# Turning the delta heads' values and keys off TensorE: VectorE blocks and a way through DRAM

## The chip, the cores and the metric

The kernel runs on the 8 cores of one Trainium2 chip. Every core computes its own 128 of the 1024 prompt tokens and one of the 8 sample rows; the cores do not talk to each other, and each recomputes the keys, values and the delta rule's state for all tokens ahead of its own. The time is device microseconds of the slowest core. A core has TensorE (PE, matrix products into PSUM), VectorE (DVE), ScalarE (ACT), GpSimd (POOL) and SyncE (SP), which here only issues transfers.

## The reference, cut to what matters

One decoder layer: a normed input is projected (`w_in`) for two groups of heads, a softmax attention with forget gates (FoX, 8 heads of 64) and a gated delta rule (GDN, 4 heads of 128), then `w_out`, a gated feed-forward part with a short convolution, and a norm. For the delta heads:

```python
qkv_c = jax.nn.silu(causal_depthwise_conv(qkv, gdn_ctx, w_gdn_conv)[0])
cq, ck = l2_normalize(cq), l2_normalize(ck)
a_mat = jnp.where(strict, bc[..., :, None] * kk * decay, 0.0)
rhs = jnp.concatenate([vc * bc[..., None], kc * (bc * jnp.exp(gcum))[..., None]], axis=-1)
sol = lax.linalg.triangular_solve(a_mat + jnp.eye(c), rhs, left_side=True, lower=True, unit_diagonal=True)
k_dec = kc * jnp.exp(gcum[..., -1:] - gcum)[..., None]
def step(s, xs):
    v_new = u_i - jnp.einsum('bhcd,bhde->bhce', w_i, s)
    o = jnp.einsum('bhcd,bhde->bhce', qd_i, s) + jnp.einsum('bhij,bhje->bhie', qk_i, v_new)
    s = s * gl_i[..., None, None] + jnp.einsum('bhcd,bhce->bhde', kd_i, v_new)
    return s, o
```

The kernel takes chunks of 128 tokens: 8 blocks for the 1024 tokens. The `k_dec` product of the last line is a sum over tokens, so it needs keys and `v_new` with tokens on the partitions; `v_new` is made from values that have tokens on the partitions, times beta.

## The kernel before, in words

The projection gives every tile with features on the 128 partitions and tokens along the row. Its 28 units stand in the list `TILES`: for the delta heads keys and values (`gk`, `gv`, units 0 to 13) and for FoX keys and values (`fk` 0 to 3 are units 15, 17, 19 and 21, `fv` 0 to 3 units 23, 25, 26 and 27), with narrow units of the core's own tokens (`gq`, `gz`, `fq`) between them. A wide unit is 3 groups of 342 tokens by 8 feature tiles by 3 products, since weights and inputs are split into a high and a low part. ScalarE makes the high part (`split`, two wide units ahead: it waits until the unit before last is projected and until the weights have come), GpSimd the low part (`low_parts`). The groups use 4 banks of PSUM in turn, so PE waits for VectorE's evacuation of the group four before. A ring of 4 slots holds the weights; SP loads them in the order of the units and runs through one list in which the other transfers stand too, so a wait in that list holds back all that follows.

A `gk` or `gv` tile is evacuated into `ext` (`conv_out`), gets its first tap from ScalarE and three more from VectorE (`taps`), then SiLU; keys are squared, summed over features by PE (`key_sums`), and scaled by VectorE (`k_scaled`). During the `fk` tiles PE makes the coupled products of a head (`coupled`), VectorE the matrix `a_t`, and SP carries its diagonal 32x32 blocks through DRAM into the layout of the solve (`blocks_transfer`, a pair of heads at a time, each a store in 4 transfers and a load). GpSimd solves them in three parts (`solve_steps`), each behind the low half of a unit's weights: units 25, 26 and 27. The result goes through DRAM into `inv_t` (`mixer_transfers`).

PE turns the values (`turn_gdn_values`, after `gk` 2, `gk` 3, `fk` 0 and `fk` 2) into PSUM, and ScalarE copies them back, scaled by beta (`vg_ready`). The keys are turned by PE in the row stage that follows the projections (`turn_chunks`, head 0 in two halves), where FoX attention, the sample row and the rest of the inverse are done; VectorE scales them on the way out of PSUM with the decay KD (`scaled_half`) into `k_dec`. Then comes the chain over the 8 blocks, the output projection and the feed-forward part.

The chain, per block and head: PE makes `inv_t` times the right side, ScalarE copies it out negated into `v_new`, PE multiplies `k_dec` by it, VectorE updates the state.

Of the kernel before, what the change touches and what calls it, by code (L numbers as in the profile page):

```python
# [22 lines left out]
P = 128  # L23
# [5 lines left out]
NG = 3  # L29
# [78 lines left out]
TURNED_AFTER = {("gk", 2): 0, ("gk", 3): 1, ("fk", 0): 2, ("fk", 2): 3}  # L108
# [97 lines left out]
ROW_PE = ("q_all", "halo_s", "halo_turn", "self_s", "turn_k0a", "turn_k0b", "turn_k1", "turn_k2", "max_turn", "turn_k3", "max_all", "sum_all", "values", "dec_sk", "dec_turn",  # L206
          "dec_pv", "outer", "dec_o", "o_sum0", "o_sum1")
ROW_ACT = ("q_all", "halo_exp", "halo_pt", "halo_cols", "exp", "rows", "o_sq", "o_std0", "o_std1")
ROW_DVE = ("halo_max", "halo_inv", "self_s", "keys0a", "keys0b", "scored", "keys1", "keys2", "biased", "max", "keys3", "below", "sums", "inverse", "masked", "delta", "dec_mix",
# [6 lines left out]
def program(nc, t):  # L216
# [8 lines left out]
    with stack:  # L225
# [6 lines left out]
        def const(name):  # L232
# [111 lines left out]
        a_dram = nc.dram_tensor("a_scratch", [2, 2 * NBLK, NB, BASE, BASE], F32, kind="Internal").ap()  # L344
        x_dram = nc.dram_tensor("x_scratch", [P, BASE, BASE], F32, kind="Internal").ap()
# [22 lines left out]
            "vf_out", "vf_turned", "vf_ready", "vg_turned", "vg_ready", "own_done", "late_ready", "own_decay", "own_products", "forget_hi", "forget_lo", "forget_ready", "q_rows_zero", "q_rows_ready", "forget_twice",  # L368
# [99 lines left out]
        def _(sp):  # L468
# [7 lines left out]
            def mixer_transfers():  # L476
# [13 lines left out]
                sp.dma_start(t["g_tail"], g_tail[:]).then_inc(S["stored"], 16)  # L490

# [22 lines left out]
            for u in range(2, UNITS):  # L514
# [17 lines left out]
                if u == RING - 1:  # L532
# [127 lines left out]
        def _(pe):  # L660
# [65 lines left out]
            def turn_gdn_values(h):  # L726
                pe.wait_ge(S["silu_done"], 2 * h + 2)
                for c in range(NBLK):
                    mm = pe.transpose(ps[:, 5 + c // 4, (c % 4) * P:(c % 4 + 1) * P], v_gdn[h][:, c * P:(c + 1) * P], ident)
                mm.then_inc(S["vg_turned"], 1)  # L730

# [8 lines left out]
            def coupled(h):  # L740
# [9 lines left out]
                if h % 2:  # L750
                    pe.wait_ge(S["vg_ready"], GH - 1 + h // 2)
                elif h:
# [23 lines left out]
            for u in range(2, len(TILES)):  # L776
# [14 lines left out]
                for head in KEY_SUMS_AFTER.get((kind, h), ()):  # L791
# [4 lines left out]
                    if head >= 2:  # L796
                        pe.wait_ge(S["vg_ready"], head - 1)
                    key_sums(head)
                if (kind, h) in TURNED_AFTER:
                    head = TURNED_AFTER[kind, h]  # L800
                    pe.wait_ge(S["k_rstd"], sums_read(min(head + 1, GH - 1)))
                    if head == GH - 1:
                        pe.wait_ge(S["q_rstd"], sums_read(0))
                    if kind == "fk":
                        coupled_read(h)
                    turn_gdn_values(head)
                if (kind, h) == ("fk", 1):
                    coupled_read(1)
                    pe.wait_ge(S["vg_ready"], GH - 1)
# [5 lines left out]
                if kind == "fv" and h:  # L815
                    if h == 1:
                        pe.wait_ge(S["vg_ready"], GH)
# [16 lines left out]
            pe.wait_ge(S["vg_ready"], GH)  # L834
# [110 lines left out]
            def below_waits(lev, h):  # L945

                if (lev, h) == (0, 0):
                    pe.wait_ge(x_loaded, 16 * NB)
                    pe.wait_ge(n_loaded, NB - 1)
                    row_need(row_dve, "keys0b")  # L950
                if lev:
# [4 lines left out]
                    if h == 1:  # L956
                        row_need(row_dve, "keys2")
# [65 lines left out]
            row_need(row_dve, "self_s")  # L1023
            done(turn_chunks(7, k_gdn[0], range(NBLK // 2)))
# [1071 lines left out]
```

## Time and profile before

| | |
|---|---|
| time, median of 3 runs | 494.69 us (494.28 to 495.05) |
| profiled execution | 495.89 us; span of its slowest core 494.1 us |
| PE busy / VectorE / ScalarE / GpSimd | 96% / 52% / 40% / 23% |
| transfers | 68.96 MB, mean 140 GB/s |
| chain that ended last | PE 85%, ACT 5%, DVE 3%, DMA 2% |

The span is from the first to the last instruction of the slowest core; the profiled execution's own time is 1.8 us longer. Busy time of PE counts matmuls that overlap, so 96% is not a distance to its peak; it says that PE seldom stands still. Projections last until some 257 us, the row stage until 316, the chain until 353, and the feed-forward part, all PE, from 362 to 487.

### The profile page before, as it was taken

The numbers are of one execution on the slowest core, as the hardware profiler recorded it, in microseconds if no ns is written. First come the engines' busy times: TensorE is split into PE (matmuls) and PEld (weight loads), VectorE is DVE, ScalarE is ACT, GpSimd is POOL, SyncE is SP. The second block draws the span as 40 slices with busy tenths as digits, with TensorE's granted clock in tenths as the row PEclk, the third lists the DMA queues.
The fourth block names the chain that finished last, engine by engine and source line by source line (L and its number), as shares of the span: only waits on it lengthen the run. The fifth ranks groups of instructions, "written<-read, shape, count | busy, mean of one in ns | idle before, by whom it ended". The sixth has DMA issues, their size and how long they took to land.

```text
span 494.1 us, 9676 instructions; the slowest of 8 cores (489.7 to 494.1 us)
## 1 busy us (share of the span) xinstructions
PE 473.3 (96%) x3911; PEld 448.1 (91%) x3911; DVE 258.1 (52%) x628; ACT 197.1 (40%) x348; POOL 113.4 (23%) x165
## 2 busy tenths in 40 slices
PE   7999997999999999999999999899999999999994
PEld 7888986999989999999996688888999999999994
DVE  3778889557786223212313668466447666662002
ACT  4897984646696342101104645433132110002101
POOL 1002203034244211167876170000020000000000
PEclk9899998999999999999998999899999999999998
DMA  7981212022220242220016400349589999896701
GB/s 191 320 237 44 66 65 85 1 86 86 86 85 2 86 114 100 29 101 2 1 47 108 171 3 23 153 146 321 176 306 304 329 299 288 293 298 226 260 1 43
DMA packets 29196, 68.96 MB, mean 140 GB/s; under 512 B 11240, under 2 KB 13680, under 8 KB 28768
## 3 DMA queue, kind: packets, MB, share of 16 engines
q1 hardware_dynamic: 28400, 63.84, 41.3%
q0 software_dynamic: 320, 4.23, 2.3%
q8 instruction: 31, 0.51, 0.4%
q10 hardware_dynamic: 432, 0.28, 0.2%
q14 instruction: 13, 0.11, 0.1%
HBM read 65.62 MB, written 2.72 MB: 138 GB/s over the span
## 4 chain that ended last, share of the span: by engine, by line
PE 85%; ACT 5%; DVE 3%; DMA 2%; issue 1%; DVEq 1%; ACTq 1%; POOL 1%; SPq 0%
PE ps L1167 16%; PE ps L193 11%; PE ps L194 11%; PE ps L195 11%; PE ps L1186 8%; PE ps L681 3%; PE ps L1100 2%; PE ps L1119 2%; DMA k_fox<-in_x 2%; PE ps L1134 2%; PE ps L884 2%; PE ps L899 2%; PE ps L713 1%; PE ps L918 1%; PE ps L759 1%
## 5 line engine op out<-in xcount | busy, mean ns | idle before, releaser
L193 PE MATMUL ps<-x_hi,w_hi 128*128 128x342 f32 x384 | 127.7, 333 | 7.1 <-DVE ext L1515 3.5
L194 PE MATMUL ps<-x_lo,w_hi 128*128 128x342 f32 x384 | 123.9, 323 | 0.0
L195 PE MATMUL ps<-x_hi,w_lo 128*128 128x342 f32 x384 | 123.7, 322 | 0.0
L193 PEld LDWEIGHTS ps<-x_hi,w_hi 128*128 128x128 f32 x384 | 73.3, 191 | 10.5 <-DVE ext L1515 3.7
L1167 PE MATMUL ps<-h_ffn,dense_ring 128*128 128x131 f32 (+1 forms) x704 | 79.4, 275 | 0.0
L1167 PEld LDWEIGHTS ps<-h_ffn,dense_ring 128*128 128x128 f32 x704 | 79.2, 191 | 0.0
L194 PEld LDWEIGHTS ps<-x_lo,w_hi 128*128 128x128 f32 x384 | 73.4, 191 | 0.6
L195 PEld LDWEIGHTS ps<-x_hi,w_lo 128*128 128x128 f32 x384 | 73.4, 191 | 0.0
L563 POOL TENSOR_TENSOR w_lo<-ring,w_hi 128x1024 fp32r<-128x1024 f32 x14 | 35.2, 2515 | 156.5 <-ACT w_hi L1197 156.5
L1553 DVE SCALAR_TENSOR_TENSOR kv_gdn<-ext,gconv,kv_gdn 128x1028 f32<-128x1028 f32 x24 | 42.3, 1761 | 10.0 <-ACT kv_gdn L1197 8.8
L1186 PE MATMUL ps<-f_act,dense_ring 128*128 128x129 f32 x352 | 40.0, 274 | 0.0
L1186 PEld LDWEIGHTS ps<-f_act,dense_ring 128*128 128x128 f32 x352 | 39.6, 191 | 0.0
L1515 DVE TENSOR_TENSOR ext<-ps,rstd 128x342 f32<-128x342 f32 (+2 forms) x44 | 17.9, 442 | 40.1 <-PE ps L195 38.2
L1197 ACT ACTIVATE w_hi<-ring 128x1024 fp32r<-128x1024 f32 (+1 forms) x17 | 17.0, 1002 | 47.8 <-PE ps L195 47.1
L1477 ACT ACTIVATE f_conv<-f_conv 128x131 f32<-128x131 f32 x22 | 6.9, 313 | 67.2 <-DVE f_conv L1977 67.2
L681 PE MATMUL ps<-v_fox,ring 128*128 128x134 f32 x192 | 24.0, 277 | 0.0
L1515 DVE TENSOR_TENSOR k_fox<-ps,rstd 128x342 f32<-128x342 f32 (+2 forms) x20 | 7.6, 396 | 31.2 <-PE ps L195 29.3
L681 PEld LDWEIGHTS ps<-v_fox,ring 128*128 128x128 f32 x192 | 23.2, 189 | 0.4 <-issue 0.3
L1990 DVE TENSOR_TENSOR x_mid<-x_mid,ps 128x129 f32<-128x129 f32 x8 | 2.3, 290 | 36.9 <-PE ps L1186 36.9
L655 POOL COPY f_tail<-f_ext 128x2 f32<-128x2 f32 x22 | 4.1, 186 | 69.4 <-DVE f_ext L1972 69.4
L1977 DVE SCALAR_TENSOR_TENSOR f_conv<-f_ext,fconv,f_conv 128x131 f32<-128x131 f32 x44 | 15.6, 356 | 3.4 <-issue 0.2
L1934 DVE SCALAR_TENSOR_TENSOR state<-state,small,ps 128x128 f32<-128x128 f32 x32 | 9.8, 344 | 13.4 <-PE ps L1134 13.3
(318 smaller groups left out, 746.1 us busy)
## 6 DMA issues: line engine op xcount, KB each, us to landing
dense_ring<-in_units SPq DMA_DIRECT2D x70, 512.0 KB, 6.0
ring<-in_units SPq DMA_DIRECT2D x31, 512.0 KB, 5.0
k_fox<-in_x SPq DMA_DIRECT2D x4, 342.0 KB, 7.7
v_fox<-in_x SPq DMA_DIRECT2D x2, 684.0 KB, 13.9
owned<-in_x SPq DMA_DIRECT2D x1, 1368.0 KB, 17.8
consts<-in_consts SPq DMA_DIRECT2D x1, 588.5 KB, 12.7
v_fox<-in_x_own SPq DMA_DIRECT2D x1, 536.0 KB, 21.7
probs<-in_x_own SPq DMA_DIRECT2D x1, 524.0 KB, 18.4
```

The source lines that it names most:

```text
L193: pe.matmul(out, w_hi, a_hi, start=first, stop=False)
L194: pe.matmul(out, w_hi, a_lo, start=False, stop=False)
L195: return pe.matmul(out, w_lo, a_hi, start=False, stop=last)
L563: pool.tensor_tensor(w_lo[:, wi % 2], slot(WIDE_UNITS[wi]), w_hi[:, wi % 2].bitcast(F32), ALU.subtract).then_inc(S["w_lo_ready"], 1)
L681: mm = pe.matmul(out[:, 0:OWNC], slot(key)[:, k], h_own[:, k], start=k == 0, stop=k == KC - 1)
L884: pe.matmul(ps[:, 2 * s + hf], q_fox[rows, p, own_queries], k_fox[rows, p, keys], start=hf == 0, stop=False, skip_group_check=hf == 1)
L1167: mm = pe.matmul(ps[:, 2 * (f % 2) + y, 0:cols.stop - cols.start], slot(u)[:, k], h_ffn[:, k, cols], start=k == 0, stop=k == KC - 1)
L1186: mm = pe.matmul(ps[:, 5 + n % 2, 0:OUTC], slot(U_DOWN + i // KC)[:, i % KC], f_act[:, f], start=f == 0, stop=f == FT - 1)
L1197: return act.activation(out, in_, ACT.Copy, scale=scale)
L1515: return dve.tensor_tensor(out, in_, rstd[0:rows, cols], ALU.mult)
L1553: ins = dve.scalar_tensor_tensor(out=dst, in0=ext[:, n % 2, i:i + CONV], scalar=gconv[:, gdn_channel(u), i:i + 1], in1=dst, op0=ALU.mult, ...
L1977: ins = dve.scalar_tensor_tensor(out=y, in0=e[:, i:i + FCONV], scalar=fconv[:, f, i:i + 1], in1=y, op0=ALU.mult, op1=ALU.add)
```

## The change

The values and keys of a delta head are turned in 32x32 blocks by VectorE (two transposes of 128x1024 in each `fk` tile, into `turned`), stored to DRAM by SP in 8 transfers that put each block in its turned place, and loaded back: the values after each head into `v_gdn`, the keys of all heads at once into `k_dec`, after the projections. PE's turns and VectorE's scaling of the keys are gone. ScalarE scales the values by beta in place, later (`SCALED_AFTER`). The decay KD, with its sign turned, is the scale of the chain's copy into `v_scaled`, which takes the place of `v_new` in the `k_dec` product; the last two blocks still need `v_new` itself, so there ScalarE makes two copies. Two groups of unit 5 are evacuated ahead of unit 3's taps (`out_early`), and ScalarE starts with a copy of one column. Several waits of PE on `vg_ready` go.

```diff
-TURNED_AFTER = {("gk", 2): 0, ("gk", 3): 1, ("fk", 0): 2, ("fk", 2): 3}
+SCALED_AFTER = {("fk", 3): 0, ("fv", 0): 1, ("fv", 1): 2, ("fv", 2): 3}
+STORED_AT = {TILES.index(("fk", h)) + RING: h for h in range(GH)}
...
+        v_dram, k_dram = (nc.dram_tensor(n, [GH, P, SEQ], F32, kind="Internal").ap() for n in ("v_scratch", "k_scratch"))
+        turned = v_flat[:, GH * QCONV + 64:GH * QCONV + 64 + 2 * SEQ].rearrange("p (a n) -> p a n", a=2)
+        v_scaled = zb[:, 0].rearrange("p (h e) -> p h e", h=GH)
...
+                sp.dma_start(k_dec[:], k_dram.rearrange("h p n -> p h n")).then_inc(S["heads_loaded"], 16)
...
+            def head_transfer(h):
+                sp.wait_ge(S["head_turned"], 2 * (h + 1))
+                for i, dram in enumerate((v_dram, k_dram)):
+                    for b in range(NB):
+                        found = turned[b * BASE:(b + 1) * BASE, i].rearrange("i (c a j) -> i c a j", c=NBLK, a=NB)
+                        place = dram[h].rearrange("(a i) (c b j) -> b i c a j", a=NB, b=NB, c=NBLK)[b]
+                        sp.dma_start(place, found).then_inc(S["head_stored"], 16)
+
+            def values_load(h):
+                sp.wait_ge(S["head_stored"], 16 * 2 * NB * (h + 1))
+                sp.dma_start(v_gdn[h][:, 0:SEQ], v_dram[h]).then_inc(S["heads_loaded"], 16)
...
+                if u in STORED_AT:
+                    head_transfer(STORED_AT[u])
+                if u - 1 in STORED_AT:
+                    values_load(STORED_AT[u - 1])
                 if u in BLOCKS_AFTER:
                     blocks_transfer(BLOCKS_AFTER.index(u))
...
-                    if head >= 2:
-                        pe.wait_ge(S["vg_ready"], head - 1)
...
-                if (kind, h) in TURNED_AFTER:
-                    head = TURNED_AFTER[kind, h]
...
-                    turn_gdn_values(head)
...
-            done(turn_chunks(7, k_gdn[0], range(NBLK // 2)))
...
-            done(turn_chunks(7, k_gdn[0], range(NBLK // 2, NBLK)))
...
-            done(turn_chunks(0, k_gdn[1]))
...
-            done(turn_chunks(2, k_gdn[2]))
...
-            done(turn_chunks(4, k_gdn[3]))
...
+            pe.wait_ge(S["vg_ready"], GH)
+            pe.wait_ge(S["heads_loaded"], 16 * (GH + 1))
...
-                    pe.matmul(chain_bank(h, ADDED), k_dec[:, h, cols], v_new[:, h], start=True, stop=True).then_inc(sc_done, 1)
+                    pe.matmul(chain_bank(h, ADDED), k_dec[:, h, cols], v_scaled[:, h], start=True, stop=True).then_inc(sc_done, 1)
...
+            copy(rstd[:, 0:1], params[:, 0:1])
...
+                if j == 0:
+                    act.wait_ge(S["head_stored"], 16 * 2 * NB * GH)
...
+                if (kind, h) in SCALED_AFTER:
+                    head = SCALED_AFTER[kind, h]
+                    act.wait_ge(S["heads_loaded"], 16 * (head + 1))
                     for c in range(NBLK):
-                        ins = copy(v_gdn[head][:, c * P:(c + 1) * P], two[:, 5 * 512 + c * P:5 * 512 + (c + 1) * P], small[:, BETA, head, c:c + 1])
+                        ins = copy(v_gdn[head][:, c * P:(c + 1) * P], v_gdn[head][:, c * P:(c + 1) * P], small[:, BETA, head, c:c + 1])
...
-                    copy(v_new[:, h], chain_bank(h, VN), -1.0).then_inc(vn_out, 1)
+                    if c >= NBLK - 2:
+                        copy(v_new[:, h], chain_bank(h, VN), -1.0)
+                    copy(v_scaled[:, h], chain_bank(h, VN), small[:, KD, h, c:c + 1]).then_inc(vn_out, 1)
...
-            out_early = {1: NG, 3: NG}
+            out_early = {1: NG, 3: NG, 5: 2}
...
+                        if u == 3:
+                            conv_out(5, 3, 0)
+                            conv_out(5, 3, 1)
...
+                    if h:
+                        dve.wait_ge(S["head_stored"], 16 * 2 * NB * h)
+                    dve.wait_ge(S["silu_done"], 2 * h + 2)
+                    for i, src in enumerate((v_gdn[h], k_gdn[h])):
+                        dve.transpose(turned[:, i], src[:, 0:SEQ]).then_inc(S["head_turned"], 1)
```

## Rows read from the trace of the kernel before

**Rows 1.** The page, busy time, share and instructions of each engine.
```profile
PE 473.3 (96%) x3911; PEld 448.1 (91%) x3911; DVE 258.1 (52%) x628; ACT 197.1 (40%) x348; POOL 113.4 (23%) x165
```
**Rows 2.** Waits of PE, 45 to 257: total us, times, longest.
```profile
PE ps L193 <- DVE ext L1515: 3.5, 1, 3.5
...
PE ps L713 <- issue: 0.7, 1, 0.7
```
**Rows 3.** Stretches: us, busy of PE, PEld, DVE, ACT, POOL; PE clock, DMA share, GB/s.
```profile
81.60:85.00 3.40, 3.40 (x14) 3.40 (x14) 2.56 (x9) 2.99 (x3) 0.83 (x1) 0.53 0.05 20
173.00:189.40 16.40, 16.40 (x113) 16.16 (x112) 4.32 (x8) 6.01 (x7) 2.37 (x1) 1.00 0.36 97
179.00:181.00 2.00, 2.00 (x16) 1.92 (x15) 1.23 (x3) 0.00 (x0) 0.00 (x0) 1.00 0.95 344
204.70:207.20 2.50, 2.50 (x22) 2.50 (x20) 1.14 (x2) 1.06 (x1) 0.10 (x1) 1.00 0.73 105
```
**Rows 4.** Timeline of VectorE around unit 3's taps: start, us, line, operation, idle before.
```profile
72.15 5.99 DVE L1553 SCALAR_TENSOR_TENSOR kv_gdn<-ext,gconv,kv_gdn 128x1028 f32<-128x1028 f32 x3 [1.82 <-ACT kv_gdn L1197]
...
80.10 1.41 DVE L1515 TENSOR_TENSOR ext<-ps,rstd 128x342 f32<-128x342 f32 x4
```
**Rows 5.** Timeline of PE, first product of unit 7.
```profile
80.66 0.43 PE L193 MATMUL ps<-x_hi,w_hi 128*128 128x342 f32 x1 [3.54 <-DVE ext L1515]
```
**Rows 6.** Timeline of ScalarE: head 1's square; unit 21's split and q's logs.
```profile
80.27 1.06 ACT L1326 ACTIVATE k_fox<-kv_gdn 128x1028 f32<-128x1028 f32 x1 [1.04 <-DVE kv_gdn L1696]
...
173.32 1.06 ACT L1197 ACTIVATE w_hi<-ring 128x1024 fp32r<-128x1024 f32 x1 [6.92 <-PE ps L195]
...
175.69 0.68 ACT L1229 ACTIVATE v_fox<-ps 128x268 f32<-128x268 f32 x2
```
**Rows 7.** Groups by line and shape: busy us, mean ns, idle before.
```profile
L1197 ACT ACTIVATE u_v<-ps 128x128 f32<-128x128 f32 x32 | 8.4, 277 | 20.8 <-PE ps L1119 20.6
...
L856 PE MATMUL ps<-consts,kv_gdn 128*128 128x128 f32 x32 | 4.5, 279 | 0.0
...
L729 PE MATMUL ps<-consts,kv_gdn 128*128 128x128 f32 x32 | 4.2, 273 | 0.2 <-issue 0.2
...
L1831 DVE STREAM_TRANSPOSE inv_n<-inv_t 32x1024 f32<-32x1024 f32 x3 | 3.7, 1231 | 0.1
```
**Rows 8.** Timeline of PE: coupled products, turns and first own units behind tiles.
```profile
179.56 0.62 PE L755 MATMUL ps<-row_parts,row_of_head 128*128 128x512 f32 x2
...
189.38 1.04 PE L729 MATMUL ps<-consts,kv_gdn 128*128 128x128 f32 x8
...
205.71 2.00 PE L681 MATMUL ps<-v_fox,ring 128*128 128x134 f32 x16
...
231.96 1.03 PE L737 MATMUL ps<-consts,ext 128*128 128x128 f32 x8
...
256.33 1.04 PE L737 MATMUL ps<-consts,ext 128*128 128x128 f32 x8
...
287.40 0.66 PE L856 MATMUL ps<-consts,kv_gdn 128*128 128x128 f32 x4
```
**Rows 9.** Timeline of SP: block stores and load, the inverse's store and loads.
```profile
203.93 1.93 SPq L498 DMA_DIRECT2D a_scratch<-a_t  x4
207.46 0.46 SPq L500 DMA_DIRECT2D owned<-a_scratch  x1
...
256.77 0.33 SPq L478 DMA_DIRECT2D x_scratch<-owned  x1
...
259.66 2.50 SPq L485 DMA_DIRECT2D inv_t<-x_scratch  x4
```
**Rows 10.** Timeline of GpSimd: start of the solve, unit 26's low half.
```profile
211.95 0.16 POOL L593 MEMSET owned<- 128x32 f32 x1 [2.47 <-DMA owned<-a_scratch]
...
220.22 2.38 POOL L563 TENSOR_TENSOR w_lo<-ring,w_hi 128x1024 fp32r<-128x1024 f32 x1 [1.01 <-ACT w_hi L1197]
```
**Rows 11.** Timeline of VectorE: the inverse's first reader.
```profile
277.96 2.49 DVE L1831 STREAM_TRANSPOSE inv_n<-inv_t 32x1024 f32<-32x1024 f32 x2
```

More of the change, by code:

```diff
@@ L205 @@
 POOL_STEPS = ("less_row0", "less_row1", "less_row2", "less_row3", "inverse_zero", "q_dec", "self", "past", "n_zero")
-ROW_PE = ("q_all", "halo_s", "halo_turn", "self_s", "turn_k0a", "turn_k0b", "turn_k1", "turn_k2", "max_turn", "turn_k3", "max_all", "sum_all", "values", "dec_sk", "dec_turn",
+ROW_PE = ("q_all", "halo_s", "halo_turn", "self_s", "max_turn", "max_all", "sum_all", "values", "dec_sk", "dec_turn",
           "dec_pv", "outer", "dec_o", "o_sum0", "o_sum1")
 ROW_ACT = ("q_all", "halo_exp", "halo_pt", "halo_cols", "exp", "rows", "o_sq", "o_std0", "o_std1")
-ROW_DVE = ("halo_max", "halo_inv", "self_s", "keys0a", "keys0b", "scored", "keys1", "keys2", "biased", "max", "keys3", "below", "sums", "inverse", "masked", "delta", "dec_mix",
+ROW_DVE = ("halo_max", "halo_inv", "self_s", "scored", "biased", "max", "below", "sums", "inverse", "masked", "delta", "dec_mix",
            "state", "dec_o", "weighed")
@@ L367, in program @@
             "k_rstd", "k_scaled", "q_ext_ready", "q_tap", "q_conv", "q_squared", "q_summed", "q_rstd", "q_scaled", "z_out", "z_ready",
-            "vf_out", "vf_turned", "vf_ready", "vg_turned", "vg_ready", "own_done", "late_ready", "own_decay", "own_products", "forget_hi", "forget_lo", "forget_ready", "q_rows_zero", "q_rows_ready", "forget_twice",
+            "vf_out", "vf_turned", "vf_ready", "head_turned", "head_stored", "heads_loaded", "vg_ready", "own_done", "late_ready", "own_decay", "own_products", "forget_hi", "forget_lo", "forget_ready", "q_rows_zero", "q_rows_ready", "forget_twice",
             "state_zero", "logf_in", "k_in", "v_in", "k_weighed", "scored", "max_ready", "exp_ready", "sum_inverted", "p_turned", "pt_act", "pv_done",
@@ L724, in turn_gates @@
                 pe.matmul(ps[:, 7, P:P + GROWS], ones[0:GROWS], gate_mag[:, 0:GROWS], start=True, stop=True).then_inc(S["gates_turned"], 1)
[L726 to L730, printed above, removed]
             def turn_values(j, b=5):
@@ L749, in coupled @@
                     pe.wait_ge(a_dve[last[1]].sem, a_dve[last[1]].at("a", last[0]))
-                if h % 2:
-                    pe.wait_ge(S["vg_ready"], GH - 1 + h // 2)
-                elif h:
+                if h == 2:
                     pe.wait_ge(S["q_rstd"], sums_read(0))
@@ L816, in _ @@
                     if h == 1:
-                        pe.wait_ge(S["vg_ready"], GH)
                         coupled_read(GH - 1)
@@ L833, in _ @@
             pe.wait_ge(S["z_ready"], 1)
-            pe.wait_ge(S["vg_ready"], GH)
             own_cols, rows_a = slice(SEQ - OWNP, SEQ), slice(R_A, R_A + 32)
@@ L949, in below_waits @@
                     pe.wait_ge(n_loaded, NB - 1)
-                    row_need(row_dve, "keys0b")
+                    row_need(row_dve, "self_s")
                 if lev:
@@ L1698, in _ @@
                         dve.wait_ge(S["small_exp"], 1)
+                        dve.tensor_scalar(small[:, KD], small[:, KD], -1.0, None, ALU.mult)
                         dve.scalar_tensor_tensor(out=small[:, KB], in0=small[:, BETA], scalar=-1.0, in1=small[:, EG], op0=ALU.mult, op1=ALU.mult).then_inc(S["small_ready"], 1)
@@ L1811, in inverse_sums @@
                 step(dve.reciprocal(per_head[:, 2], per_head[:, 2]))
-            def scaled_half(h, hf, b, name):
-                row_need(row_pe, name)
-                factor = small[:, KD, h, 4 * hf:4 * hf + 4].unsqueeze(2).broadcast_to([P, 4, P])
-                return dve.tensor_tensor(half(k_dec[:, h], hf), bank(b, 0), factor, ALU.mult)
-            def scaled_keys(h, b):
-                scaled_half(h, 0, b, f"turn_k{h}")
-                step(scaled_half(h, 1, b + 1, f"turn_k{h}"))
             def blocks_turned(b):
```

19 lines of the change are left out of this document (1 added, 18 removed).

## The prediction

> **What bounds the kernel now.** I read the busy shares first, then the waits of TensorE (PE) in the projection stage, then the stretch around its one large wait, then the engines and the queue that feed PE there. PE is busy for 96% of the span [rows 1], so what leaves PE's list in a stretch where it never waits comes off the end. From 45 to 257 us it waited for VectorE 3.5 us, once, and a further 0.7 us with no releaser named [rows 2]. The 3.5 us lie before unit 7: its bank is free when VectorE has evacuated unit 5's first group, and VectorE first does unit 3's taps and head 0's scaling and comes to that evacuation at 80.10 [rows 4]. Behind the wait, from 81.6 to 85, the granted clock was 0.53, the 1.2 GHz level [rows 3]: 3.4 us at about half speed, 1.6 us lost.
>
> **Early evacuation.** Unit 5's first two groups are now evacuated ahead of unit 3's taps. VectorE is idle for 1.8 us there [rows 4] and the groups are done; two evacuations of 0.45 us fit, so the taps start no later. PE then starts unit 7 at 77.1 instead of 80.66 [rows 5]. After one group of 3.8 us it meets the key sums of head 1, which need ScalarE's square, 80.27 to 81.3 [rows 6]: a wait of 0.45. Saved: 3.5 + 1.6 - 0.45 = 4.65. Upper bound 5.1. Lower bound 2.15: the evacuations push the taps back by their 0.9, PE waits 1.35 there and the clock falls again.
>
> **Turns taken from PE.** Four heads of values, 8 transposes each: line 729, x32, 4.2 us busy [rows 7], of which a group holds the path some 0.9; 3.7 together. The 0.7 us without a releaser is a wait for `vg_ready` ahead of the key sums of head 3, which the diff deletes: 0.7. The keys' turns (line 856, x32, 4.5 us [rows 7]) lie in the row stage. The two half turns, as at 287.40 [rows 8], stand ahead of matmuls whose data was ready: 1.2 us together. The other three fill time in which PE waits for a small copy, and give nothing. VectorE's scaling of the keys goes too, under PE's work: 0. Since the solve ends later (below) and the page gather starts behind it, I take 0.7 for the stage, bounds 0 and 4.5.
>
> **VectorE's new work.** Eight transposes of 128x1024. The nearest row is 32x1024 at 1.23 us [rows 7]. I take 1.23, as the columns are the same: 2.5 us per `fk` tile. Upper bound four times that, 9.9, if it goes by partitions. VectorE is busy 4.3 of 16.4 us of such a tile [rows 3], so PE is not held by either, but at the bound each head's stores start 7.4 us later.
>
> **ScalarE.** The 32 copies that scale the values are moved, not removed; ScalarE is busy 6.0 of 16.4 us in a tile [rows 3]: 0, and 2 us a head if that cover is gone. In the chain the decay rides on a copy of the same shape. In the last two blocks each head has a second copy, 0.28 us [rows 7]: PE waits for the first head's and the others overlap, 0.55 for both blocks, bounds 0.3 and 2.2. The early copy moves a table load ahead of the inputs, but the first projection ends on the last piece of x: 0.
>
> **The stores, where the change can lose.** Each head sends values and keys, 1.05 MB, to DRAM in 8 transfers of 128-byte runs. The nearest thing in the trace is the block stores of line 498: the same runs from SBUF to DRAM, 4 x 64 KB. In 204.7 to 207.2 they moved at 105 GB/s with the queues 0.73 busy, so 144 when full, against 344 GB/s for weights [rows 3]. A head takes 7.3 us. Its runs lie 4 KB apart, the blocks' 128 bytes. Lower bound 5.2 us, 8 issues at 0.63 to 0.65 (the four of line 485 took 2.50 [rows 9]); upper bound double, 14.6. I take 7.3.
>
> They go through SP's queue, which now stops for `head_turned` and a unit later for `head_stored`, with weights and block transfers behind. Count from PE's end of `fk` 2 (T2, 189.4 before) and of `fk` 3 (T, 205.7); without the turn T is T2 + 15.4 [rows 8]. *Head 2:* evacuation and transposes to T2 + 3.2, first data 0.9 later (line 498 issues at 203.93, its data begins near 204.8), stores to 11.4, the first pair's block stores (1.8) to 13.2, receipt 0.5. Behind them blocks, units 24 and 25 and turned values, 1.83 MB at 344 GB/s, end at T2 + 19.9 = T + 4.5. *Head 3:* data from T + 4.5 to 11.8, the second pair's blocks to 13.6, receipt 14.1. Loading the blocks until GpSimd (POOL) goes on took 4.5 us (207.46 to 211.95 [rows 9, 10]): T + 18.6, where it was T + 6.2. **GpSimd starts the solve 12.4 us late.**
>
> What is late next: the solve's first part took 7.3 us and only behind it does GpSimd make the low half of unit 26's weights, 2.4 us [rows 10]; with 0.3 to PE, T + 28.6. PE wants that unit at T + 27.2 (205.71 to 231.96, and a turn [rows 8]). Stall 1.4, and 1.6 more if the clock falls as behind the other wait: **3.0**, bounds 0 and 17 (double stores). PE's last projection then ends at T + 53.5 and the solve, 43.5 us of work (211.95 to 256.8 less its waits), at T + 62: 8.6 us after PE, where it was 0.4 [rows 8 to 10]. The inverse's store and loads were issued in 5.4 us [rows 9] and land perhaps 4.5 on, so it is there 18.5 us after PE's end; VectorE first reads it 21.5 after (277.96 [rows 11]). Covered, by 3 us.
>
> Unit 21 comes later too. Head 0 is stored 11.9 us after `fk` 0, the unit lands 5 later, and ScalarE's split, table load and logs take 3.05 (173.32 to 176.37 [rows 6]): 20.0, where PE's coupled products of `fk` 2 want the result at 21.9 (15.4 and 179.56 less 173.1 [rows 8]). Covered, by 1.9.
>
> **Sum.** -4.65 - 3.7 - 0.7 + 3.0 - 0.7 + 0.55 = -6.2 on the profiled execution's 495.89 (span 494.1): 489.7. The median of the runs shown is 494.69, so 488.5.
>
> **Rivals.**
> 1. *The stores are slow: slower than before.* For it: no row has runs 4 KB apart. Against it: the 144 GB/s. With s us per head the stall at unit 26 grows by 2(s - 7.3), as two heads lie in its path, and above 9.2 PE waits s - 9.2 at `fk` 2. It eats 6.2 us at s = 10.0, 105 GB/s. At 14.6 it costs 14.6 + 5.4 more: 508.5.
> 2. *All is covered.* Stores at their issue rate, 5.2 us, bring the blocks at T + 14.4 and unit 26's low half at T + 24.4: no stall, 485.5. For it: issues of 0.48 us each at line 498 [rows 9].
> 3. *The late solve eats the row stage.* The inverse, the 2 MB of keys and the page gather share the queues; if one comes 3 us after its reader, 3 are given back: 491.5. For it: only 3 us of cover.
> 4. *The early wait only moves* to the key sums, the lower bound above: 491.0.
> 5. *A strided store is another thing altogether*, at a tenth of 144 GB/s: 73 us a head, four in a row 292, from 153; unit 26 would start near 460 instead of 227 and the kernel end near 720. Against it: the block stores are strided too and reached 144.
>
> The Trainium skill, in "VectorE: DVE Perf Modes", section The three transpose paths, warns of this: a plain DMA copy that transposes by access-pattern strides is 19 times slower than the crossbar's when the innermost destination stride is large. By it a head would take an estimated 58 us (1.05 MB at 344 GB/s, times 19) and the kernel end near 665. The block stores do not agree with such a factor: 344 to 144 is 2.4.
>
> **How the numbers follow.** Chances: forecast 0.43 (its own range 486.5 to 490.5), rival 1 0.22, rival 2 0.16, rival 3 0.13, rival 4 0.05, rival 5 0.01. About 0.2%, 1 us, is what a measurement of this kernel can tell from no change. Faster by more than that: the forecast, rivals 2 and 4, and 0.11 of rival 3, 0.75. Within it: 0.02 of rival 3 and 0.03 of rival 1, 0.05. Slower: the rest, 0.20. The range runs from rival 2 with another 1 us of the row stage, 484.5, over rivals 3 and 4 into the first third of rival 1, 496.5; left out is some 0.17 above and little below.
>
> **What would show it.** Right: unit 7 starts near 77 and the wait for the key sums after it is under 0.5; the new transposes take 1.2 us; a head's stores last 7 to 8 us from first data; GpSimd's memset of the blocks comes 18 to 19 us after `fk` 3; PE waits 1 to 2 us for GpSimd before unit 26 with a lower clock behind it, and not at the coupled products of `fk` 2; the last projection ends 6 us earlier than 256.3. Wrong: stores above 9 us a head, a wait at `fk` 2, or PE idle in the row stage for the inverse or the pages.

## The result, and the profile after

The changed kernel takes 507.68 us (median of 4 runs, 505.91 to 508.44), the kernel before 494.67 beside it: a ratio of 1.0259, 95% interval 1.0238 to 1.0281, slower. The forecast was 488.5, with a range to 496.5: 19 us too low. On another chip the ratio was 1.0198 (1.0110 to 1.0286). On the last two chips one die ran at a lower clock in every run, of the kernel before too, so there the ratio is that of the slowest core of the other die (cores 0 to 3), called "die" below.

First the busy shares, then the waits of PE from 45 to 257 in the profile of the changed kernel, to be held against [rows 1, 2]. (The line numbers of the two kernels differ a little: 194 to 196 are the projections' products, 768 the first product of a head's coupled products, 734 the key sums.)

```profile
PE 472.9 (94%) x3847; PEld 447.4 (89%) x3847; DVE 260.8 (52%) x629; ACT 200.5 (40%) x357; POOL 113.7 (23%) x165
...
PE ps L194 <- POOL w_lo L584: 5.4, 1, 5.4
PE ps L768 <- ACT v_fox L1223: 3.5, 1, 3.5
PE ps L734 <- ACT k_fox L1323: 0.6, 1, 0.6
```

PE is busy for as long as before, with 64 products fewer, since the granted clock is lower (mean 0.966, before 0.983), and it stands still 11 us longer in the span. The early wait of 3.5 us and the 0.7 without a releaser are gone, as forecast. Two others took their place: 3.5 at the coupled products of `fk` 2, and 5.4 ahead of unit 26. All eight cores have both, 1.9 to 3.6 and 4.2 to 6.2 us. Waits of the rest of the span:

```profile
PE ps L981 <- DVE zb L1834: 3.1, 2, 2.4
PE ps L964 <- issue: 2.4, 1, 2.4
PE ps L981 <- ACT zb L1191: 1.6, 3, 0.7
```

The page's chain of what ended last also names who was late: PE has 48% of it, where it had 85% before, and the gather of cached keys, GpSimd's solve and a load of weights are in it. Some of its long pieces in order of time (start, us, what; `issue` is time for which the chain names no releaser, and GpSimd's own row further down has 11.30 us there as a wait for the load of the blocks):

```profile
162.44 6.92 DMA ring<-in_units
...
200.86 6.59 DMA ring<-in_units
208.61 2.39 POOL w_lo L584
211.00 11.28 issue
229.64 2.34 POOL w_lo L584
...
279.07 17.05 DMA ring<-in_cache_k,row_of
296.19 2.37 POOL ring L661
```

SP's queue, head 0's stores and the second pair's blocks behind head 3's, against [rows 9]:

```profile
150.99 3.13 SPq L503 DMA_DIRECT2D v_scratch<-v_fox  x4
154.16 3.60 SPq L503 DMA_DIRECT2D k_scratch<-v_fox  x4
157.81 1.00 SPq L544 DMA_DIRECT2D ring<-in_units  x1
162.06 0.34 SPq L507 DMA_DIRECT2D kv_gdn<-v_scratch  x1
162.44 0.43 SPq L544 DMA_DIRECT2D ring<-in_units  x1
...
202.47 5.48 SPq L503 DMA_DIRECT2D v_scratch<-v_fox  x4
207.99 4.16 SPq L503 DMA_DIRECT2D k_scratch<-v_fox  x4
212.24 2.77 SPq L515 DMA_DIRECT2D a_scratch<-a_t  x4
218.41 0.49 SPq L517 DMA_DIRECT2D owned<-a_scratch  x1
```

A head is stored 11.1 us after the first issue (150.99 to 162.06), where the forecast's terms make 8.7. Unit 21, whose load follows at 162.44, so reaches ScalarE late; its split and q's logs, against [rows 6]:

```profile
169.38 1.06 ACT L1191 ACTIVATE w_hi<-ring 128x1024 fp32r<-128x1024 f32 x1 [13.66 <-DMA ring<-in_units]
...
171.75 0.68 ACT L1223 ACTIVATE v_fox<-ps 128x268 f32<-128x268 f32 x2
```

GpSimd: start of the solve, unit 26's low half [rows 10], then the gather of pages and the weighing of the cached keys:

```profile
222.30 0.16 POOL L614 MEMSET owned<- 128x32 f32 x1 [11.30 <-DMA owned<-a_scratch]
...
229.64 2.34 POOL L584 TENSOR_TENSOR w_lo<-ring,w_hi 128x1024 fp32r<-128x1024 f32 x1
...
279.07 0.99 POOL L629 DMA_INDIRECT ring<-in_cache_k,row_of  x1 [0.46 <-issue]
...
296.19 9.29 POOL L661 TENSOR_TENSOR ring<-ring,v_sum 128x1024 f32<-128x1024 f32 x4 [13.81 <-DMA ring<-in_cache_k,row_of]
```

In the kernel before, the gather was issued 8.8 us earlier, and what the weighing waited for was not the gather but a transpose of VectorE:

```profile
270.24 0.99 POOL L608 DMA_INDIRECT ring<-in_cache_k,row_of  x1 [0.46 <-issue]
...
285.84 9.35 POOL L640 TENSOR_TENSOR ring<-ring,v_sum 128x1024 f32<-128x1024 f32 x4 [12.29 <-DVE inv_n L1831]
```

VectorE after the change reads the weighed keys, and copies that PE needs stand behind that read:

```profile
291.23 0.41 DVE L1834 COPY zb<-ps 128x256 f32<-128x256 f32 x1
298.58 1.22 DVE L1785 TENSOR_REDUCE s_dec<-ring 128x16 f32<-128x1024 f32 x1 [6.93 <-POOL ring L661]
...
300.28 0.42 DVE L1834 COPY zb<-ps 128x256 f32<-128x256 f32 x1
```

VectorE idles 6.93 us here, and PE behind it. What the clock adds is in the stretches behind the waits (columns as in [rows 3]):

```profile
171.60:177.00 5.40, 4.42 (x22) 4.37 (x23) 1.29 (x2) 3.81 (x6) 1.26 (x1) 0.68 0.91 135
232.00:235.00 3.00, 2.87 (x10) 2.90 (x11) 0.00 (x0) 2.96 (x10) 2.10 (x4) 0.50 0.01 3
290.00:300.00 10.00, 5.97 (x118) 5.06 (x116) 3.06 (x5) 4.07 (x7) 3.81 (x2) 0.82 0.34 70
300.00:312.00 12.00, 9.87 (x208) 9.06 (x208) 7.09 (x13) 4.20 (x9) 5.52 (x4) 0.58 0.01 1
```

The granted clock falls behind each of the three, longest in the row stage. By core 0's times the 11.0 us of span divide as follows. PE's last projection ends 0.7 later, so the two waits and their clock took all that had been saved. From there to the first product that reads `dense_ring` (the output projection) it takes 107.3 instead of 97.7: 9.6. The rest loses 0.7. On cores 1 to 3 the last projection ends 1.0 to 6.9 later than on the same core before, and the stretch behind it takes 7.0 to 8.0 longer.

### The profile page after: what moved, and what is told of

It reads as the page before. It is cut to its first block, busy times and chain, and to the rows that moved or that the text cites. A ratio compares the mean times of both kernels' runs of the same rounds, so it can differ in the third digit from the quotient of the medians.

```text
span 505.1 us, 9594 instructions; the slowest of 8 cores (497.3 to 505.1 us)
## 1 busy us (share of the span) xinstructions
PE 472.9 (94%) x3847; PEld 447.4 (89%) x3847; DVE 260.8 (52%) x629; ACT 200.5 (40%) x357; POOL 113.7 (23%) x165
## 4 chain that ended last, share of the span: by engine, by line
PE 48%; DVE 10%; DMA 10%; ACT 10%; POOLq 8%; issue 6%; POOL 2%; SPq 2%; DVEq 2%; ACTq 1%
PE ps L1161 16%; PE ps L1180 8%; DVE kv_gdn L1552 4%; DMA ring<-in_cache_k,row_of 3%; POOLq L599 3%; POOLq L596 3%; PE ps L194 3%; PE ps L195 3%; PE ps L196 3%; DMA v_fox<-in_x 3%; DMA ring<-in_units 3%; PE ps L1092 2%; PE ps L1113 2%; PE ps L1128 2%; PE ps L702 2%
## 5 line engine op out<-in xcount | busy, mean ns | idle before, releaser
L1552 DVE SCALAR_TENSOR_TENSOR kv_gdn<-ext,gconv,kv_gdn 128x1028 f32<-128x1028 f32 x24 | 44.2, 1842 | 9.2 <-ACT kv_gdn L1191 8.0
L1982 DVE TENSOR_TENSOR x_mid<-x_mid,ps 128x129 f32<-128x129 f32 x8 | 2.3, 290 | 36.9 <-PE ps L1180 36.9
L1969 DVE SCALAR_TENSOR_TENSOR f_conv<-f_ext,fconv,f_conv 128x131 f32<-128x131 f32 x44 | 15.6, 355 | 3.3
## 6 DMA issues: line engine op xcount, KB each, us to landing
k_dec<-k_scratch SPq DMA_DIRECT2D x1, 2048.0 KB, 12.6
```

Source lines behind the costliest of these rows:

```text
L1552: ins = dve.scalar_tensor_tensor(out=dst, in0=ext[:, n % 2, i:i + CONV], scalar=gconv[:, gdn_channel(u), i:i + 1], in1=dst, op0=ALU.mult, ...
L1969: ins = dve.scalar_tensor_tensor(out=y, in0=e[:, i:i + FCONV], scalar=fconv[:, f, i:i + 1], in1=y, op0=ALU.mult, op1=ALU.add)
```

## The experiments

The table has all kernels in their own profiles, cores 0 to 3, lowest and highest, in us: end of PE's last projection; how long after it the solve ends; issue of the page gather to the weighing; PE's last projection to VectorE's first read of the weighed keys; from that read to the first product that reads `dense_ring`.

| kernel | ratio to before | projections end | solve after | gather | first read | to output |
|---|---|---|---|---|---|---|
| before | 1 | 254.7-256.5 | 0.3 | 12.5-15.6 | 35.4-37.0 | 59.5-60.7 |
| the change | 1.026 | 255.7-261.6 | 7.8-8.8 | 15.5-17.3 | 39.9-41.4 | 61.0-65.9 |
| after_again (the same) | 1.020 | 254.7-260.0 | 7.5-8.6 | 16.2-18.2 | 40.7-41.2 | 60.7-63.0 |
| early_alone | 0.992 | 249.4-250.1 | 0.3 | 12.1-13.1 | 35.4 | 59.5-60.9 |
| transfers_left_out | 0.987 | 245.2-245.4 | 0.3-0.4 | 12.9-14.0 | 34.4 | 59.9-63.7 |
| keys_after_pages | 1.008 | 254.1-260.4 | 7.4-7.8 | 9.0-9.9 | 34.4-34.9 | 61.6-66.6 |
| blocks_first | 1.011 | 247.7-249.2 | 6.6-8.5 | 15.0-18.3 | 39.9-41.9 | 63.0-63.6 |
| weights_first | 0.998 | 244.8-247.6 | 4.4-8.4 | 11.5-17.1 | 34.4-42.0 | 60.8-62.1 |
| whole_rows | 1.002 | 244.6-246.2 | 8.2-9.3 | 14.9-18.7 | 41.0-41.9 | 60.5-65.8 |
| near_runs | 1.021 (die) | 252.5-259.6 | 7.3-8.6 | 15.2-17.4 | 39.4-41.1 | 60.8-62.8 |
| blocks_between_keys | 0.988 | 244.9-246.6 | 1.6-5.3 | 8.5-13.5 | 34.4 | 59.8-67.3 |
| no_fill_again (the same) | 0.987 (die) | 244.9-247.0 | 1.6-5.6 | 8.5-15.0 | 34.4-36.0 | 61.3-63.6 |
| blocks_between | 0.992 (die) | 244.6-247.0 | 1.7-4.6 | 14.7-18.8 | 34.4-39.3 | 60.9-63.0 |
| beside_again (the same) | 0.992 (die) | 245.0-248.8 | 1.6-5.2 | 12.2-15.2 | 34.4-36.1 | 62.8-66.0 |
| turns_unread | 0.987 (die) | 244.8-249.9 | 1.9-4.6 | 10.1-14.1 | 35.3-36.9 | 60.1-61.4 |
| fill_again (the same) | 0.984 (die) | 244.4-246.6 | 1.6-6.1 | 8.9-13.4 | 35.3 | 60.1-61.2 |
| values_only | 0.984 (die) | 244.5-246.3 | 0.4-1.7 | 12.6-14.9 | 35.4-37.0 | 59.5-60.7 |
| values_only_again | 0.985 (die) | 244.9-246.9 | 0.3-0.9 | 13.5-15.5 | 35.4-37.0 | 59.5-60.7 |

**Is it the transfers?**

```diff
-                if u in STORED_AT:
-                    head_transfer(STORED_AT[u])
-                if u - 1 in STORED_AT:
-                    values_load(STORED_AT[u - 1])
...
-                sp.dma_start(k_dec[:], k_dram.rearrange("h p n -> p h n")).then_inc(S["heads_loaded"], 16)
```

> The changed kernel without the way through DRAM: no head stores, no loads of values and keys; VectorE still makes its 32x32 block transposes, the chain multiplies the unturned keys and values, so the turning itself is left out. Theory 1 (the whole loss comes from the transfers: what they hold up in SP's queue and what they share the queues with): no wait of PE at the coupled products of fk 2 nor ahead of unit 26, GpSimd's solve starts again 6 us after fk 3, the page gather takes its 11.4 us, and the time is the prediction's sum without its stall and without most of the row stage's price: 495 - 4.65 - 3.7 - 0.7 - 0.7 + 0.5, some 485 to 486. Rival (the change in the chain, the moved copies of ScalarE or VectorE's transposes cost the time): it stays above 495.

The waits of VectorE and ScalarE for the transfers go with them, and the values and keys stay unturned. Ratio 0.9870 (0.9817 to 0.9923), expected 0.980 to 0.982: a loss became a gain by leaving the transfers out, so the loss comes from them. No wait of PE over 1 us was left from 40 to 257. The projections ended 9.3 to 11.3 us earlier than on the same cores before, where the forecast gave its three terms 9.05.

> The kernel before with the early evacuation of unit 5's two groups alone. The prediction's term: 4.65 us less (bounds 2.15 to 5.1), a ratio of 0.9906; unit 7 starts near 77 instead of 80.66 and the wait for the key sums is under 0.5. Rival (the wait moves to the key sums): 2.15, a ratio of 0.996.

```diff
-            out_early = {1: NG, 3: NG}
+            out_early = {1: NG, 3: NG, 5: 2}
...
+                        if u == 3:
+                            conv_out(5, 3, 0)
+                            conv_out(5, 3, 1)
```

0.9922 (0.9894 to 0.9949), some 3.9 us; 4.65 lies within. PE's wait for the key sums is 0.6. The projections end at 249.4 to 250.1, and without PE's value turns, in transfers_left_out, 4.5 earlier still (forecast: 3.7 + 0.7). Both savings are there.

**The key load beside the page gather.**

```diff
-                sp.dma_start(k_dec[:], k_dram.rearrange("h p n -> p h n")).then_inc(S["heads_loaded"], 16)
...
                 sp.dma_start(t["g_tail"], g_tail[:]).then_inc(S["stored"], 16)
+                sp.wait_ge(S["k_in"], 16)
+                sp.dma_start(k_dec[:], k_dram.rearrange("h p n -> p h n")).then_inc(S["heads_loaded"], 16)
```

> The changed kernel with one transfer moved: the 2 MB load of the turned keys is issued when the gather of cached keys has landed, not 8 us ahead of it. Theory 1a (of the row stage's loss, the part beyond the late solve is the key load sharing the queues with the page gather): the gather takes 11 to 12 us instead of 17.05, GpSimd's weighing starts 5.5 us earlier after its issue, PE's wait of 7 us in the row stage falls to under 2, the clock behind it holds, and the time falls by 6 to 9, to some 499 to 502. Rival (the gather is slow since it starts later, or the key load does not matter): the gather stays at 17 and the time within 1 us of 507.7. The waits at fk 2 (3.5) and at unit 26 (5.4) stay by both.

1.0081 (1.0051 to 1.0112): 1.8% below the change's first ratio, 1.2% below its second. Both were taken on other chips, and the second interval just touches this one, so the stage is the better witness. GpSimd, core 3:

```profile
282.70 0.99 POOL L630 DMA_INDIRECT ring<-in_cache_k,row_of  x1 [0.46 <-issue]
...
292.64 9.30 POOL L662 TENSOR_TENSOR ring<-ring,v_sum 128x1024 f32<-128x1024 f32 x4 [6.63 <-DMA ring<-in_cache_k,row_of]
```

The gather took 9.9 us, though it started as late as with the change, and VectorE's first read is back at 34.4 to 34.9 behind PE. So the late solve alone is covered. The waits at `fk` 2 (1.4 to 4.2 on cores 0 to 3) and unit 26 (4.9 to 6.2) stayed, and so did some loss of clock.

**The order in SP's list.**

```diff
+                if u in BLOCKS_AFTER:
+                    blocks_transfer(BLOCKS_AFTER.index(u))
                 if u in STORED_AT:
                     head_transfer(STORED_AT[u])
                 if u - 1 in STORED_AT:
                     values_load(STORED_AT[u - 1])
-                if u in BLOCKS_AFTER:
-                    blocks_transfer(BLOCKS_AFTER.index(u))
```

> The changed kernel with the block transfers of a pair put ahead of the head stores of the same place in SP's list. Theory 1b (the solve is late since the second pair's blocks stand behind head 3's stores): GpSimd's memset of the blocks comes 12 to 15 us after the end of fk 3 instead of 22.7, PE's wait ahead of unit 26 falls from 5.4 to under 1.5, the solve ends some 6 us after PE's last projection instead of 8.9, the pages come 3 us earlier against PE, and the time falls by 8 to 11, to 497 to 500. The wait at fk 2 (3.5) stays. Rival (the waits come from the bytes that the stores move, in whatever order): unit 26's wait stays, since its weights still stand behind the stores, and the time falls by under 3.

1.0108 (1.0064 to 1.0152), at the slow edge of the expected ratios. On cores 0 to 3 the wait at unit 26 fell to 0.8 or less, while the one at `fk` 2 stayed at 1.6 to 3.1 (1.9 to 3.5 with the change). But the solve still ended 6.6 to 8.5 after PE, whose own end had come forward with it, and the gather still met the key load: the row stage lost as much as before.

```diff
-STORED_AT = {TILES.index(("fk", h)) + RING: h for h in range(GH)}
+STORED_AT = {TILES.index(("fk", h)) + RING + 2: h for h in range(GH)}
...
+                if u == BLOCKS_AFTER[1] + 1:
+                    blocks_transfer(1)
+                if u - 1 in STORED_AT:
+                    values_load(STORED_AT[u - 1])
```

> The changed kernel with another order in SP's list: each head's stores come after the next two weight loads instead of ahead of them, the first pair's blocks ahead of head 1's stores and the second pair's ahead of the loads of units 26 and 27. The same bytes, the same number of transfers, the key load where the change has it. Theory 1 (order, not bytes): no wait at fk 2 nor at unit 26, the solve starts 6 to 7 us after fk 3 as before the change and ends with PE's last projection, near 248; the page gather then starts 14 us after that as before, still shares the queues with the key load and lands some 5 us later than before against PE, of which GpSimd had 4 to spare: 486 to 489. Rival (bytes: the stores take the queues whatever their order): waits of the same size in other places, and over 500.

0.9977 (0.9951 to 1.0002): both waits gone with the same bytes, projections as without the transfers. The time missed what was expected, since SP stood waiting for the first pair's blocks and head 2's stores moved into the second pair's way: the solve was 4 to 8 us late again, and on the slowest core PE waited 5.2 us for VectorE in the row stage (1.1 to 1.2 on the other three of cores 0 to 3). The next kernel keeps the later stores, and puts the blocks between the heads and the key load behind the pages:

```diff
+                if u == BLOCKS_AFTER[0]:
+                    blocks_transfer(0)
+                if u == BLOCKS_AFTER[1]:
+                    blocks_load(0)
+                    blocks_transfer(1)
+                    blocks_load(1)
```

> The changed kernel with the same transfers in another order: weight loads ahead of a head's stores as in weights_first, but the first pair's blocks loaded back only behind head 2's stores and the second pair's blocks right after them; the key load behind the gather of pages. Theory 1 (the loss is order in SP's list and the key load beside the page gather): the second pair's blocks are stored 2 us ahead of the end of fk 3, the solve starts 5 to 8 us after it and ends within 1 us of PE's last projection, near 245; the gather starts 14 us later and takes 10; no wait of PE over 1.5 us; the output weights' products start at 341 to 345 (354.2 before, 364.4 with the change), and the ratio to before is 0.978 to 0.988, as without the transfers (0.987). Rival (the bytes cost time in any order): ratio 0.995 or more, with a wait of over 3 us somewhere between 150 and 310.

0.9883 (0.9816 to 0.9950), as without the transfers; from slower than before to faster with every byte of the change. SP, core 0:

```profile
194.50 2.22 SPq L516 DMA_DIRECT2D a_scratch<-a_t  x4
199.15 0.49 SPq L520 DMA_DIRECT2D owned<-a_scratch  x1
...
246.42 0.33 SPq L482 DMA_DIRECT2D x_scratch<-owned  x1
```

The solve's result leaves at 246.42, 1.5 us behind PE's last projection (expected: within 1); the other three are 2 to 5 late and the gather still comes in time. The last stretch, 59.8 to 67.3, is uneven; more on this below. With the key load beside the gather again:

> The order of blocks_between_keys, but the key load again where the change has it, beside the gather of pages. It is the missing corner: with the late solve alone (keys_after_pages) GpSimd's weighing was in time, with both PE waited 7 us. Theory 1 (only the two together pass the cover: the solve 8 us late, and a gather of 17 us instead of 10 to 14): on cores whose solve ends within 3 us of PE's last projection VectorE reads the first weighed keys 34.4 to 36 us after PE's last projection as without the transfers (40 to 42 with the change), no wait of PE over 2.5 us, and a ratio of 0.985 to 0.993. Rival (sharing the queues is enough by itself): the gather takes 15 us or more, PE waits 4 us or more, a ratio of 0.995 or more.

> blocks_between once more: the solve nearly on time, the key load beside the gather of pages. Theory 1: cores whose solve ends within 3 us of PE's last projection read the first weighed keys 34.4 to 36 us after it although the gather takes 15 us or more; later ones wait up to 5 us; a ratio 0.002 to 0.006 above no_fill_again. Rival (sharing the queues is enough by itself): every core waits 4 us or more, 0.010 or more above.

Die ratios 0.9915 and 0.9924, against 0.9872 for no_fill_again beside the second: half a per cent for the meeting. In blocks_between the core whose solve ended 1.7 late read at 34.4 though its gather took 16.8; those 4.0 to 4.6 late read at 36.4 to 39.3. In beside_again all four read at 34.4 to 36.1. It takes both, a late solve and a shared queue, to make PE wait long.

**Is it the runs of 128 bytes?** Two kernels store other runs (and so leave out the turning).

```diff
-                        place = dram[h].rearrange("(a i) (c b j) -> b i c a j", a=NB, b=NB, c=NBLK)[b]
+                        place = dram[h][b * BASE:(b + 1) * BASE]
```

> The changed kernel with the head stores' target in the order of the source: 4 KB runs instead of 1024 runs of 128 bytes a transfer; the blocks are not put in their turned places, so the turning is left out, while bytes, number of transfers, order and waits are the same. Theory 1 (the loss is the time that 128-byte runs hold SP's queue): a head's 8 stores are issued in 3 to 5 us instead of 7 to 10 and are stored 5 to 6 us after the first issue instead of 11, PE waits neither at fk 2 nor at unit 26, the solve ends less than 3 us after PE's last projection. The key load still meets the gather (15 us or more), so some of the row stage's wait stays: a ratio of 0.985 to 1.000. Rival (number of transfers and bytes, not runs): stores and waits as with the change, 1.02.

1.0016 (0.9995 to 1.0038), just above what was expected. SP, core 3:

```profile
151.83 1.72 SPq L503 DMA_DIRECT2D v_scratch<-v_fox  x4
153.60 1.82 SPq L503 DMA_DIRECT2D k_scratch<-v_fox  x4
155.46 0.42 SPq L544 DMA_DIRECT2D ring<-in_units  x1
157.70 0.34 SPq L507 DMA_DIRECT2D kv_gdn<-v_scratch  x1
```

Issued in 3.6 us and stored in 5.9, the stores leave no wait at `fk` 2 and 0.5 at unit 26. Yet the solve ended 8 to 9 us after PE and the row stage lost all it had lost: the order does that even with fast stores.

```diff
-                        place = dram[h].rearrange("(a i) (c b j) -> b i c a j", a=NB, b=NB, c=NBLK)[b]
+                        place = dram[h].rearrange("p n -> (p n)").rearrange("(b n i j) -> b i n j", b=NB, i=BASE, j=BASE)[b]
```

> The changed kernel with the head stores' 128-byte runs laid beside those of the neighbouring partitions, as the block stores have them, instead of 4 KB apart; the blocks do not land in their turned places, so the turning is left out. Theory (the size of the run sets the rate, not the distance): the same issue times, 6.5 to 9 us for a head's 8 stores, 140 to 155 GB/s with the queues full, and the waits at fk 2 and at unit 26 stay. Rival (the distance costs, as rival 1 of the prediction has it): the stores are issued in 5 to 6 us and both waits shrink below 2.

Die ratio 1.021, and on core 0 8 stores issued in 6.6 us, waits of 3.6 and 4.2: as with the change. The size of the run matters; its distance made no difference that shows.

**What PE's key turns were worth.**

```diff
             joined(3)
+            turn_chunks(2, k_gdn[2])
             below(4)
```

and likewise for the other heads at their old places.

> blocks_between_keys with the 32 turns of the keys put back into PE's list at their old places in the row stage; nobody reads what they write. They cost PE some 4.5 us of work. Theory 3 (the turns filled gaps: without them PE is busy 4.8 of 6 us at 280 to 304 and the granted clock falls to 0.5 to 0.8 there on most cores, which gives the saving back): the clock stays at 1.00 from 275 to 310 on most cores, the time from VectorE's first read of the weighed keys to the first product of the output weights is 59.5 to 61 us on every core (60 to 67 without the fill), and the ratio to before is 0.980 to 0.988, no worse than without them. Rival (the clock falls for another reason, the fill only costs): the same clock, and 3 to 4.5 us more, a ratio of 0.993 to 0.998.

> turns_unread once more beside the same kernel without the fill. Theory 3 (the gaps left by the keys' turns cost the clock): PE's granted clock 0.97 or more from 279 to 305 on most cores, the first read of the weighed keys to the output weights 60 to 61.5 us on every core, and a ratio 0.001 to 0.006 below that of no_fill_again. Rival: the fill costs what it takes, the ratio is 0.002 or more above.

> blocks_between_keys once more. Theory 3: the clock at 279 to 305 is 0.75 to 0.93 on most cores though PE starts the stage at the same time as with the fill, and the stretch from the first read of the weighed keys to the output weights is 60 to 67 us, uneven over the cores. Ratio 0.985 to 0.992.

Side by side on one chip the die ratios were 0.9842 with the fill and 0.9872 without: 1.7 us, 95% interval 0.3 to 3.1. On another chip the kernel with the fill had 0.987, no better than those without it (0.987 and 0.988). The same stretches of core 0, first no_fill_again, then fill_again:

```profile
279.00:289.00 10.00, 8.76 (x282) 7.96 (x276) 8.49 (x14) 7.00 (x14) 5.90 (x3) 0.92 0.48 192
289.00:305.00 16.00, 13.22 (x247) 11.84 (x245) 4.81 (x13) 5.81 (x11) 1.01 (x1) 0.93 0.43 134
```

```profile
279.00:289.00 10.00, 9.78 (x300) 8.70 (x300) 8.36 (x13) 6.80 (x13) 5.75 (x3) 1.00 0.37 145
289.00:305.00 16.00, 14.08 (x263) 12.55 (x260) 5.03 (x14) 6.76 (x14) 1.01 (x1) 1.00 0.37 134
```

Work that nobody reads costs nothing that shows, and in the one direct comparison it gains 0.3%: PE is busy 9.78 instead of 8.76 of 10 us and keeps its clock. In the two kernels' four profiles the clock from 279 to 305 was 0.98 to 1.00 on all eight of these cores with the fill, and 0.80 to 0.93 on seven of eight without. The eighth, core 0 of blocks_between_keys, had the same gaps and kept its clock:

```profile
279.00:289.00 10.00, 8.76 (x276) 8.01 (x273) 7.15 (x15) 6.45 (x14) 3.02 (x2) 1.00 0.02 6
```

So the gaps do not cost the clock each time. The last stretch is 60.1 to 61.4 on the cores with the fill, 61.3 to 67.3 on the seven, and 59.8 on the eighth.

**The part worth keeping.** The values alone through DRAM, the keys by PE:

```diff
-                for i, dram in enumerate((v_dram, k_dram)):
...
+                        sp.dma_start(place, found).then_inc(S["head_stored"], 16)
...
+            done(turn_chunks(2, k_gdn[2]))
```

> Only the values go through VectorE and DRAM, in the order of blocks_between; the keys are turned by PE and scaled by VectorE in the row stage as before the change, the chain's copies too, and there is no key load; the early evacuation stays. Half the stores. By the reasons so far: PE's last projection ends near 245 (256.4 before, 249.8 with the early evacuation alone), the row stage and the chain as before (VectorE's first read 35.4 us after PE's last projection, 59.5 to 61 on to the output weights), in all 11 us less than before at a full clock: a ratio of 0.978 to 0.985, the best of all kernels here. Rival (the values' turns gave little, the gain is the early evacuation): 0.990 to 0.993 as early_alone.

> values_only once more, in the same job as the next three, since one die of the chip was disturbed in every run of it before. From its undisturbed cores (498.85 against 506.8 for the kernel before): a ratio of 0.978 to 0.987 by the reasons of the study; 0.990 or more would say that all but the early evacuation is worth nothing on a whole chip.

Die ratios 0.9843 and 0.9847 (498.85 against 506.8 us, 502.3 against 510.1): faster than both kernels, with projections ending at 245 to 247 and the later stages as before. The two with the fill come out the same or 0.3% above; what the slowest of all eight cores would gain stays open.

## Why the prediction was wrong, by its steps

On core 0 the span grew by 11.0 where 6.2 was to go. Of these 17.2 us, 6.7 lie ahead of PE's last projection, 9.8 between it and the output projection, and 0.7 behind.

- **Early evacuation, value turns, the deleted wait** (9.05): right, and 0.2 to 2.2 us too low together, as transfers_left_out shows.
- **VectorE's transposes** (1.23): 1.22 us each (x8, 9.4 busy). Right. The moved copies of ScalarE: no wait of PE goes back to them.
- **The stores** (7.3 us a head, 144 GB/s): from 152.5 to 159 the queues moved 142 GB/s at a busy share of 0.93, and head 0's packets ran from 152.3 to 160.0, 7.7 us, so rate and size were right. The times around them were too short: 1.3 us to the first packet where 0.9 was taken, and 2.0 from the last packet until SP goes on where 0.5 was taken, together 11.1 us from issue to stored against 8.7 (9.5 to 11.1 on cores 0 to 3). The Trainium skill, "DMA: Bandwidth & Descriptors", Anatomy of one DMA, says of GpSimd's path that most of a transfer's fixed time of some 2 us is the wait for the write's receipt, longest into HBM; for SP's stores of heads 0 and 1 this trace has 0.4 to 2.0 us from the last packet until SP goes on (cores 0 to 3), so it agrees only for the longest.
- **T + 18.6 for the solve** became T + 22.85 (T = 199.45): the loads between the heads' stores ended 3.1 late (207.0), the stores behind them took 1.7 more (until 217.8), the receipt 0.1 more, the load of the blocks 0.6 less. PE wanted unit 26 at T + 27.2 as forecast, so the stall was 5.4, not 1.4: a term too small by 4 us. The stall grew as in rival 1, but not for its reason: the rate held, and runs laid side by side (near_runs) were no faster.
- **"Covered, by 1.9" at `fk` 2**: missed. Head 0 was stored 3.2 later and unit 21 landed 1.9 later than taken (6.92 us instead of 5), and PE waited 3.5.
- **The solve 8.6 us behind PE**: 8.8, but by two misses that cancel: the solve ended 4.5 later than T + 62 and PE 4.2 later than T + 53.5, both for the late blocks. Its first reader, the inverse's transposes, was not held, as forecast.
- **"I take 0.7 for the stage"** is the step that failed most. From PE's last projection to the output it was 9.6 slower where 0.7 was to be gained. The forecast worked out the cover of one reader of the late solve, the inverse. For the page gather, which it knew to start later, it only lowered the 1.2 us of the half turns to 0.7, without working out whether the pages would come in time. GpSimd's weighing stands behind that gather, and VectorE reads its result in order ahead of copies for PE. The gather had some 4 us to spare (270.24 plus its 11.4 against 285.84) and came 9 us late, and 6 us longer beside the key load. Rival 3 named this mechanism, at 0.13 and with 3 us. With the key load behind the gather (keys_after_pages) VectorE's first read came 5 to 7 us earlier, and the ratio to before, taken on other chips, was lower by 6 to 9 us. Even the gain of 0.7 did not come: without any transfers the stretch took 94.3 to 98.1 us on cores 0 to 3, where it had taken 94.9 to 97.7.
- **The keys' turns as a gain**: without them PE's row stage has gaps, and on most cores a lower clock gives back about what the work cost, or more. The forecast priced turns that filled waits at nothing; in the one direct comparison the fill was worth 0.3%.
- **The chain** (0.55): its copies with a scale per partition take 371 ns, not 277 [rows 7], and the forecast gave this nothing. The one core of blocks_between_keys that kept its clock needs 59.8 for the last stretch against 59.5; that fits 0.55, but the missing turns are in it too, so the term was not measured alone.
- **Rival 5** did not come: a head was stored in 11.1 us where it had 73, and in 5.9 with 4 KB runs, which is a factor of 1.9. The factor 19 of the Trainium skill ("VectorE: DVE Perf Modes", The three transpose paths) compares a strided copy with the crossbar's transpose, and no run here has the latter; the estimated 58 us that the prediction made of it were far off.

## What to carry to other kernels

When a result comes later, list every reader of it, and of everything queued behind it on its engine, until each has its spare time beside it; and count what new transfer will share the queues with the one that has least. Ask of a transfer first where it stands in its queue's list: here order alone, with the same bytes, made 1.020 into 0.988 on one chip. Removing matrix work from PE's gaps can cost the clock there, and so gain nothing.

## What the runs showed of the hardware

- The same kernel before took 494.7 us on the first chip and 512.9 and 513.6 on two others. On the first the feed-forward part was granted a clock of 1.00 (364.5 to 487), on another, with early_alone, 0.83 (355 to 490), with PE busy all of the time in both. From 45 to 240 the clock was 0.97 to 1.00 on cores 0 to 3 of every chip, so the stages ahead of the feed-forward part can be compared over chips, and whole times only as ratios.
- A gather of 2 MB took 9.0 to 9.9 us with the key load behind it (keys_after_pages), 10.3 to 11.4 in the kernel before, and 15.5 to 17.2 with the change, beside a 2 MB load that was issued 6 to 9 us ahead of it.
- 1 MB in 128-byte runs held SP's own issue for 6.8 to 9.7 us (the change, core 0), in 4 KB runs for 3.6 where nothing else was under way. The queues were busy all the same, 0.93 at 142 GB/s (152.5 to 159) and 0.91 at 247 GB/s (152.5 to 156 in whole_rows, core 3).
